# A hybrid mLSTM and S5 layer on eight cores: order of the work between the value stage and the output projection, and filler matmuls in two waits of TensorE

**Trace summary.** The page is one execution under the profiler, slowest core; times in us unless marked ns, Lnnn a source line. Parts: engine busy times, 40 slices in busy tenths (PEclk is TensorE's granted clock), DMA queues, the critical chain, the costliest instruction groups (busy, mean ns, idle before and its releaser), DMA issues.

```text
span 909.3 us, 12514 instructions; the slowest of 8 cores (902.8 to 909.3 us)
## 1 busy us (share of the span) xinstructions
PE 861.8 (95%) x5006; PEld 624.5 (69%) x5006; DVE 609.9 (67%) x705; ACT 540.8 (59%) x716; POOL 247.2 (27%) x339
## 2 busy tenths in 40 slices
PE   3899999999999989898999999999999999999995
PEld 3799989877777657666646866666666666666653
DVE  2734233344246397583887589899988989898775
ACT  3633412542354443237868478978887778887764
POOL 1002931593569799993010000000000000000001
PEclk9899989999999999998999899999999999999998
DMA  9856443243443287998999879999999999999993
GB/s 240 141 75 71 48 49 70 61 103 82 105 94 70 59 156 137 190 195 263 315 289 344 303 259 339 347 346 328 344 344 347 332 344 344 322 344 349 347 325 109
DMA packets 62716, 202.92 MB, mean 223 GB/s; under 512 B 17149, under 2 KB 19457, under 8 KB 48738
## 3 DMA queue, kind: packets, MB, share of 16 engines
q1 hardware_dynamic: 59782, 199.20, 75.3%
q0 software_dynamic: 608, 1.78, 0.6%
q10 hardware_dynamic: 2268, 1.14, 0.5%
HBM read 200.27 MB, written 1.83 MB: 222 GB/s over the span
## 4 chain that ended last, share of the span: by engine, by line
PE 82%; DVE 8%; DMA 6%; ACT 2%; issue 1%; POOL 0%; SPq 0%; POOLq 0%; ACTq 0%; DVEq 0%
PE psum L1261 36%; PE psum L748 23%; PE psum L720 4%; PE psum L759 4%; DMA raw<-in_w_down 3%; PE psum L772 2%; DVE lo L1757 2%; DMA raw<-in_w_in 2%; DVE lo L1776 1%; PE psum L1275 1%; PE psum L842 1%; PE psum L831 1%; DMA g_rows<-in_g_post_ffn 1%; PE psum L854 1%; PE psum L900 1%
## 5 line engine op out<-in xcount | busy, mean ns | idle before, releaser
L1772 DVE SCALAR_TENSOR_TENSOR lo<-raw,g_col,hi 128x1024 fp32r<-128x1024 f32 x192 | 219.8, 1192 | 24.4 <-ACT hi L1321 21.6
L1321 ACT ACTIVATE hi<-raw,g_col 128x1024 fp32r<-128x1024 f32 x192 | 196.5, 1074 | 43.2 <-PE psum L1261 43.0
L1757 DVE SCALAR_TENSOR_TENSOR lo<-raw,g_col,hi 128x512 fp32r<-128x512 f32 (+1 forms) x96 | 112.3, 1209 | 120.9 <-ACT hi L1303 67.4
L1776 DVE TENSOR_TENSOR lo<-raw,hi 128x1024 fp32r<-128x1024 f32 x128 | 150.2, 1219 | 27.2 <-ACT hi L1324 26.9
L1324 ACT ACTIVATE hi<-raw 128x1024 fp32r<-128x1024 f32 x128 | 128.3, 1054 | 44.9 <-PE psum L1261 22.3
L748 PE MATMUL psum<-hi,xt_hi 128*128 128x512 f32 x320 | 133.5, 417 | 10.1 <-DVE lo L1757 10.1
L1261 PE MATMUL psum<-hi,ht_hi 128*80 128x512 f32 x352 | 139.3, 396 | 1.5 <-ACT sg L1711 1.5
L1261 PE MATMUL psum<-lo,ht_hi 128*80 128x512 f32 x352 | 139.0, 395 | 0.0
L1261 PE MATMUL psum<-hi,ht_lo 128*80 128x512 f32 x352 | 139.0, 395 | 0.0
L748 PE MATMUL psum<-hi,xt_lo 128*128 128x512 f32 x320 | 128.8, 403 | 0.0
L748 PE MATMUL psum<-lo,xt_hi 128*128 128x512 f32 x320 | 128.8, 402 | 0.0
(11 more groups left out here) (421 smaller groups left out, 1248.1 us busy)
## 6 DMA issues: line engine op xcount, KB each, us to landing
raw<-in_w_down SPq DMA_DIRECT2D x44, 1024.0 KB, 26.9
raw<-in_w_in SPq DMA_DIRECT2D x64, 512.0 KB, 7.0
raw<-in_w_gate SPq DMA_DIRECT2D x32, 1024.0 KB, 12.9
raw<-in_w_up SPq DMA_DIRECT2D x32, 1024.0 KB, 15.3
raw<-in_w_out SPq DMA_DIRECT2D x16, 1024.0 KB, 10.6
raw<-in_w_gate SPq DMA_DIRECT2D x16, 768.0 KB, 21.6
raw<-in_w_up SPq DMA_DIRECT2D x16, 768.0 KB, 20.4
xrow<-in_x_rows SPq DMA_DIRECT2D x4, 1024.0 KB, 12.0
```

What stands on the lines that cost most here:

```text
L1321: act.activation(hi_of(n)[:, half], raw_of(n)[:, half], ACT.Copy, scale=g_col[:, k:k + 1]).then_inc(hi_ready, 1)
L1757: m = dve.scalar_tensor_tensor(out=lo_of(n)[:, cols], in0=raw_of(n)[:, cols], scalar=g_col[:, k:k + 1], in1=hi_of(n)[:, cols].bitcast(F32) ...
L1772: dve.scalar_tensor_tensor(out=lo_of(n)[:, half], in0=raw_of(n)[:, half], scalar=g_col[:, k:k + 1], in1=hi_of(n)[:, half].bitcast(F32), op ...
L1776: dve.tensor_tensor(lo_of(n)[:, half], raw_of(n)[:, half], hi_of(n)[:, half].bitcast(F32), ALU.subtract).then_inc(lo_ready, 1)
```

**Starting point.**

- device time, median of 3 runs: 919.22 us
- lowest of the runs: 916.55 us
- profiled execution: 911.38 us
- its span, slowest core (core 7): 909.3 us
- spans of the 8 cores: 902.8 to 909.3 us
- busy: TensorE, VectorE, ScalarE, GpSimd: 861.8, 609.9, 540.8, 247.2 us
- one low part of 128x1024 on VectorE (line 1776), mean: 1219 ns
- mean granted TensorE clock, core 7: 0.978
- HBM read and written: 200.27 MB and 1.83 MB

**Computes.**

```python
D_MODEL, SEQ, DEC_BATCH, DEC_SEQ = 2048, 512, 8, 16
A_HEADS, A_DV, A_DQK = 4, 256, 128
D_A = D_B = 1024; D_FF = 5632

def mlstm_chunk(c0, n0, m0, q, k, v, li, lf):
    ...
    s = jnp.einsum('bthd,bshd->bhts', q, k) * jnp.exp(dmat - m_t[..., None])
    g_inter = jnp.exp(inter - m_t)
    num = jnp.einsum('bhts,bshv->bthv', s, v) + jnp.einsum('bht,bhvd,bthd->bthv', g_inter, c0, q)
    den = jnp.sum(s, axis=-1) + g_inter * jnp.einsum('bhd,bthd->bht', n0, q)
    h = num / maximum(abs(den), exp(-m_t))
    ...

def s5_chunk(...):
    ...
    y = (jnp.einsum('gip,blgp->blgi', c_re, s_re)
         - jnp.einsum('gip,blgp->blgi', c_im, s_im) + d_skip * u)

def token_mixers(h, ...):
    proj = h @ p['w_in']
    ...
    hn = hs * lax.rsqrt(jnp.mean(hs * hs, axis=-1, keepdims=True) + EPS) * g_mh
    out_a = (hn * jax.nn.sigmoid(og)).reshape(bt, seqlen, D_A)
    z = jax.nn.gelu(ys)
    gate = jax.nn.sigmoid((z.astype(h.dtype) @ p['w_glu'] + p['b_glu']).astype(f32))
    out_b = z * gate
    mix = jnp.concatenate([out_a, out_b], axis=-1) @ p['w_out']
    return mix, states

def layer(x, ...):
    hm = rmsnorm(x, p['g_pre_mix'])
    mix, st = token_mixers(hm, ...)
    x = x + rmsnorm(mix, p['g_post_mix'])
    hf = rmsnorm(x, p['g_pre_ffn'])
    ff = (jax.nn.silu(hf @ p['w_gate']) * (hf @ p['w_up'])) @ p['w_down']
    return x + rmsnorm(ff, p['g_post_ffn']), st
```

**Patch.**

- The converted parts of the first two w_glu units are made inside the value stage, half by half, since the value loop no longer stops two units short. The high slots of the later units move to other addresses for that, and so do the places of the 15 raw slots and the events that their first loads wait for.
- On TensorE the S5 outputs move from behind the key scores to behind the value products, into PSUM banks 0 and 1, and the transposed old state is made in two halves, in banks 0 and 1. The transposed keys 0 and 1 move from ahead of the w_glu units to behind the first of them.
- ScalarE takes the exponentials ahead of the output gates, and loads the table of Gelu with a small activation. Gelu of z, its high part and its low part are made in two halves, and a w_glu unit waits for its half alone.
- VectorE makes the decay and the scaled queries ahead of z, and the chain of the heads (reciprocal, mean) stands ahead of or between low parts.
- The transposes of the last row tile, in one piece before, are put behind four tiles of the first unit, a quarter each.
- `keep_running` gives TensorE matmuls of the identity with itself, whose results nobody reads: 12 in the wait ahead of the first unit, 9 in the wait ahead of the transposes for the feed-forward stage.

The diff, with blank lines left out:

```diff
--- before.py
+++ after.py
@@ -79,8 +79,8 @@
 RAW1, HI1, RAW3, HI3 = 3, 2, 15, 3
-RAW3_PLACE = [5, 6, 7, 2, 0, RAW1, 1, RAW1 + 1, 8]
-RAW3_AFTER = [U_V + 8, U_V + 10, U_V + 13, U_GLU - 2, U_GLU - 1, U_GLU - 1] + [U_GLU] * (RAW3 - 9)
+RAW3_PLACE = [5, 6, 7, 2, 0, 1, 8]
+RAW3_AFTER = [U_V + 8, U_V + 10, U_V + 13, U_GLU - 2, U_GLU - 1] + [U_GLU] * (RAW3 - 8)
 DEAD_X = {26: U_GLU, 28: U_GLU + 1, 31: U_GLU + 2}
@@ -249,10 +249,10 @@
     hi1 = [at(f"hi1_{s}", [P, UNIT], RING + 8 * KB * (RAW1 + s), F32R) for s in range(HI1)]
-    raw3_at = [RING + 8 * KB * place for place in RAW3_PLACE] + [M + (9.5 + 8 * HI3) * KB, S + 8 * KB, S, XT + 48 * KB, M + 53 * KB, M + 61 * KB]
+    raw3_at = [RING + 8 * KB * place for place in RAW3_PLACE] + [M + 33.5 * KB, S, S + 8 * KB, M + 9.5 * KB, M + 17.5 * KB, XT + 48 * KB, M + 53 * KB, M + 61 * KB]
     raw3 = [at(f"raw3_{s}", [P, UNIT], place) for s, place in enumerate(raw3_at)]
     lo3 = [at(f"lo3_{s}", [P, UNIT], place, F32R) for s, place in enumerate(raw3_at)]
-    hi3 = [at(f"hi3_{s}", [P, UNIT], M + 9.5 * KB + 8 * KB * s, F32R) for s in range(HI3)]
+    hi3 = [at(f"hi3_{s}", [P, UNIT], place, F32R) for s, place in enumerate((RING + 24 * KB, RING + 32 * KB, M + 25.5 * KB))]
     def raw_of(n):
         return (raw1 if n < U_GLU else raw3)[raw_slot(n)]
@@ -606,14 +606,17 @@
                 if U_GLU <= n < U_GLU + len(RAW3_AFTER):
                     sp.wait_ge(unit_done, RAW3_AFTER[n - U_GLU])
-                    if raw_slot(n) == 9:
-                        sp.wait_ge(y_done, BLOCKS)
-                    elif raw_slot(n) == 10:
-                        sp.wait_ge(pt_ready, 1)
+                    if raw_slot(n) == 7:
+                        sp.wait_ge(own_states, 1)
+                    elif raw_slot(n) == 8:
                         sp.wait_ge(arg_done, 2)
                         sp.wait_ge(m_stored, 32)
+                    elif raw_slot(n) == 9:
+                        sp.wait_ge(pt_ready, 1)
+                        sp.wait_ge(y_done, BLOCKS)
                 elif n in RAW3_JOIN and n < U_FFN:
                     sp.wait_ge(ob_ready, 2)
@@ -690,11 +693,17 @@
             def parts_of(n):
                 return hi_of(n), lo_of(n)
-            def transpose_rows(t):
-                pe.wait_ge(diag_ready, t + 1)
+            def keep_running(bank, count):
+                for _ in range(count):
+                    pe.matmul(psum[:, bank, 0:P], ident[:], ident[:], start=True, stop=True)
+            def transpose_rows(t, quarters=range(4)):
+                if quarters[0] == 0:
+                    pe.wait_ge(diag_ready, t + 1)
                 n = ROWS[t]
-                for q in range(4):
+                for q in quarters:
                     if t >= 2:
                         pe.wait_ge(tr_lo, 4 * (t - 2) + q + 1)
                     for k in range(4):
@@ -903,6 +912,8 @@
+            pe.wait_ge(tr_lo, 4 * (PT - 1) - 2)
+            keep_running(1, 12)
             pe.wait_ge(tr_lo, 4 * PT)
             for n in range(U_S5, U_V):
                 group = min(n // 4, 2)
@@ -916,8 +927,8 @@
                             m.then_inc(row_tile, 1)
                         if t % 2:
                             side_task(n, 2 * i + t // 2)
-                        if (n, i, t) == (0, 0, 1):
-                            transpose_rows(PT)
+                        if n == 0 and (i, t) in ((0, 1), (0, 2), (0, 3), (1, 0)):
+                            transpose_rows(PT, (4 * i + t - 1,) if i == 0 else (3,))
                     if n == 0:
                         continue
                     if n in (4, U_KQ) and i == 0:
@@ -1057,9 +1068,10 @@
             def s5_outputs():
                 pe.wait_ge(own_states, 1)
-                pe.wait_ge(og_ready, 2)
                 for k in range(BLOCKS):
-                    out = psum[:, 7 * (k // 4), TO * (k % 4):TO * (k % 4 + 1)]
+                    if k % 4 == 0:
+                        pe.wait_ge(cts_ready, 2 + k // 4)
+                    out = psum[:, k // 4, TO * (k % 4):TO * (k % 4 + 1)]
                     for r in range(2):
                         for q in range(BP):
                             pair = BP * k + q
@@ -1084,15 +1096,15 @@
                         part_ends(m, half)
             key_exponents()
             key_scores()
-            s5_outputs()
             stream_scores()
+            def turn_old_state(half, bank):
+                for b in range(H * half, H * (half + 1)):
+                    m = pe.transpose(psum[:, bank, P * (b % 4):P * (b % 4 + 1)], c0_old[:, b, :], ident[:])
+                m.then_inc(c0_turned, 1)
             pe.wait_ge(c0_loaded, 16)
-            for b in range(2 * H):
-                if b == H:
-                    pe.wait_ge(z_in, 1)
-                m = pe.transpose(psum[:, 6 + b // 4, P * (b % 4):P * (b % 4 + 1)], c0_old[:, b, :], ident[:])
-            m.then_inc(c0_turned, 1)
+            turn_old_state(0, 0)
             pe.wait_ge(pt_ready, 1)
@@ -1106,6 +1118,8 @@
             pe.wait_ge(pt_ready, 2)
             pe.wait_ge(qg_ready, 1)
+            turn_old_state(1, 1)
+            s5_outputs()
             pe.wait_ge(cts_ready, 3)
             for pair in range(H // 2):
                 for part in range(2):
@@ -1126,17 +1140,17 @@
                     m = pe.transpose(psum[0:n, 6 + t % 2, P * h:P * (h + 1)], kk[:, h, P * t:P * t + n], ident[:])
                 m.then_inc(kt_done, 1)
-            turn_keys(0)
-            turn_keys(1)
             pe.wait_ge(em_ready, 1)
             for n in range(U_GLU, U_OUT):
                 c, j = divmod(n - U_GLU, 2)
-                if n == U_GLU:
-                    pe.wait_ge(z_lo_ready, 1)
+                if n < U_GLU + 2:
+                    pe.wait_ge(z_lo_ready, n - U_GLU + 1)
                 row_unit(n, psum[0:TO, c, :], (z_hi, z_lo), slice(0, TO), 4 * j, j == 0, j == 1
                          ).then_inc(unit_done, 1)
+                if n == U_GLU:
+                    pe.wait_ge(og_ready, 2)
+                    turn_keys(0)
+                    turn_keys(1)
             turn_keys(2)
             turn_keys(3)
@@ -1215,6 +1229,8 @@
             m.then_inc(cs_done, 1)
+            pe.wait_ge(mix_normed, 4)
+            keep_running(3, 9)
             pe.wait_ge(diag_ready, TT + 1)
             for k in range(KT):
                 m = pe.matmul(psum[:, k // 4, TO * (k % 4):TO * (k % 4 + 1)], xres[:, P * k:P * (k + 1)], hid_diag[:],
@@ -1289,6 +1305,11 @@
             def hi_half(n, i):
+                if n >= U_GLU:
+                    act.wait_ge(raw_loaded(n), 16 * raw_use(n))
+                    act.wait_ge(*part_done(n - HI1, i))
+                    act.activation(hi_of(n)[:, HALVES[i]], raw_of(n)[:, HALVES[i]], ACT.Copy).then_inc(hi_ready, 1)
+                    return
                 act.wait_ge(raw1_loaded[raw_slot(n)][i], 16 * raw_use(n))
                 if n >= HI1:
                     act.wait_ge(*part_done(n - HI1, i))
@@ -1310,7 +1331,7 @@
                     hi_half(n, 1)
                     return
                 act.wait_ge(raw_loaded(n), 16 * raw_use(n))
-                if U_GLU <= n < U_GLU + HI3:
+                if n == U_GLU + HI3 - 1:
                     act.wait_ge(y_done, BLOCKS)
                 elif n >= U_GLU + HI3:
@@ -1516,7 +1537,6 @@
                                    psum[first:first + ROWS[t], V_BANK[t], :].rearrange("p (h v) -> p h v", h=2),
                                    ACT.Copy).then_inc(v_stored, 1)
-                more = n + 2 < U_GLU
                 if (kind, u) == ("v", 0):
                     act.activation(q_row[:], psum[0:RQ, 7, :], ACT.Copy).then_inc(q_evac, 1)
                     for k in range(H - 1):
@@ -1569,15 +1589,14 @@
                     act.wait_ge(unit_done, U_V + VO_ORDER.index(("v", 5)) + 1)
                     act.dma_start(c0_old[:], a["state_mlstm_c"][0, 0].rearrange("h (v p) d -> p (h v) d", v=2)
                                   ).then_inc(c0_loaded, 16)
-                elif more:
+                else:
                     hi_half(n + 2, 0)
                 if (kind, j) == ("v", 3):
                     act.wait_ge(ones_ready, 1)
                     for t in range(PT):
                         act.wait_ge(v_tile, PT * c + t + 1)
                         value_evac(t)
-                if more:
-                    hi_half(n + 2, 1)
+                hi_half(n + 2, 1)
                 if (kind, j) == ("v", 3):
                     act.wait_ge(unit_done, n + 1)
                     value_evac(PT)
@@ -1587,12 +1606,6 @@
                     act.dma_start(o["m_p"], r_m[:, SEQ - 1:SEQ]).then_inc(m_stored, 16)
                     act.dma_start(o["m_s"], r_m[:, T - 1:T]).then_inc(m_stored, 16)
-            act.wait_ge(unit_done, U_GLU)
-            for c in range(2):
-                act.activation(og[0:TO, 2 * c, :], psum[0:TO, 6 + c, 0:DV], ACT.Sigmoid)
```

(76 more changed lines are left out.)

**Predicted.** TensorE was taken to bound the kernel until the feed-forward stage, where the weight stream runs level. Gains of 2 + 3 + 2.5 + 1.5 = 9 us, 8 taken to pass, gave 911 us, between 901 and 920.

**After the run.** The edit hardly moved the run time (-0.34%).

The changed kernel takes 915.48 us (median of 19 runs, 913.24 to 925.76); the kernel before, 919.79 us beside it. Some executions, 6 of these 19 of the kernel before, take up to 9% longer, and the ratios compare the others alone, so they are not the quotients of the medians given. The ratio is 0.9966, with a 95% interval of 0.9954 to 0.9978, so 0.34% or 3.1 us were won (2.0 to 4.2 us), where 8.2 us were forecast.

What follows compares the result with a forecast made beforehand.

Steps and rivals of the forecast that it cites:

- The step that failed: Weight stream ahead of the feed-forward stage: about 9 us of idle time to give up, so 8 of TensorE's 9 us pass.
- The start: First 12 us, granted clock 0.72, a loss of 3.4 us: dummy matmuls and spread transposes give back 2 us.
- Moving the S5 outputs: Behind the value products, with exponentials ahead of output gates: wins about half of the stall and clock loss there, 3 us.
- converting two w_glu units earlier: From 436 to 459 us: four low parts of 1.2 us leave VectorE's queue, z chain and output units start earlier, 2.5 us.
- The nine fillers ahead of the feed-forward stage: 16 us at clock 0.68, a loss of 5.1 us: nine dummies fill only the end of that wait, 1.5 us.
- The feared way to the slower side: S5 outputs and z behind value products: issue stall only moves, later buffers delay stream 8 us, ending 927 us; no own chance.

**Why the prediction was wrong in size.**

**The main cause.** The change saves TensorE about 9 us, but the kernel only 3.1 us (ratio 0.9966, and 0.34% of 919.79 us is 3.1), because the feed-forward stage can't run faster than its weights arrive. The same extra products were put into that stage of both kernels, so that TensorE is slower than the stream (the TensorE-bound pair, in what follows): the kernel before then took 973.03 us and the changed one 964.04 us, a difference of 9.0 us. With the stage as it is (the plain pair), TensorE's busy time from 533 to 868 us fell from 332.8 to 327.9 us, as means of the eight cores of the two profiled executions, while the DMA share stayed 1.00. TensorE now waits there for weights, 4.9 us more.

**The step that failed** is the last one of the prediction: it set the 9 us that TensorE would win against 9 us of idle time of the stream, and let 8 pass, where 3.1 passed. Idle time of the stream, read from the DMA share, is not free for use one for one. In the changed kernel the share from 512 to 528 us rose from 0.61 to 0.98, and from 436 to 459 us from 0.87 to 0.97, 5.9 and 2.3 us of transfer time regained. But from 421 to 436 us it fell from 1.00 to 0.77, 3.5 us lost (these are the slowest cores; as means of the eight cores 5.3 and 3.1 us were regained and 1.5 us lost). One of the early loads waits for the S5 outputs, which now begin 10 us later (416.9 and 426.9 us, means of eight cores), and the loads behind it in SyncE's queue wait with it: 5.0 us in the kernel before (core 7, first line), 8.0 us in the changed one (core 0, second line), from 412 to 440 us.

```profile
SPq L611 <- PE psum L1067: 5.0, 1, 5.0
```

```profile
SPq L619 <- PE psum L1079: 8.0, 1, 8.0
```

Counted in bytes the stream regained less than its share says. From 411 to 533 us, as means of the eight cores, the share rose from 0.90 to 0.96, more than 7 us of 122, but the rate only from 299 to 310 GB/s: 1.3 MB more, which is 3.9 us at the 340 GB/s that the kernel before moved at share 1.00. That is near the 3.1 us that were won. The rate inside the feed-forward stage may count too: at share 1.00 the profiled executions moved 340 GB/s before and 337 GB/s after, 0.9% of 335 us, or 3 us. These are single executions, and that of the kernel before was an unusually fast one, so the 3 us are not a cost of the change that is shown. That the stream takes the gain is shown; how its loss divides between the late loads and the rate is not. A kernel with the S5 outputs put back ahead was to tell, but it also made TensorE wait 3.7 us for the old state, and left the share at 0.66 from 422 to 434 us.

The Trainium skill, "HBM Reference", Specifications (TRN2), says that with both cores of a memory domain streaming each gets about 358 GB/s. The traces of the kernel before and the changed one show 336 to 341 GB/s a core over the 335 us at share 1.00 with all eight cores at it, below that figure; the measured rate is the one to reckon with.

**The sum of TensorE's gains came out at the measured 9.0 us by luck: its terms missed in both directions.** They were forecast at 2, 5.5 and 1.5 us and came out at 0.6, 4.4 and 4.2 us.

- The start (12 filler matmuls ahead of the first unit, and the transposes of the last row tile spread) was put at 2 us. The granted clock did go from 0.72 to 1.00 between 35 and 47 us, but from the first tile product to the key exponents the mean of the cores fell only from 377.8 to 377.2 us in the TensorE-bound pair, 0.6 us, and did not fall in the plain pair (376.8 and 378.2 us). Between 341 and 411 us TensorE waits for loads of w_in and their conversions, and these waits move by more than the gain from one execution to the next. (From 36 to 412 us they come to 5.8 and 7.4 us in the two traces of the kernel before, plain and with extra products, and to 7.5 and 7.1 us in those of the changed one, means of eight cores.)
- Moving the S5 outputs was put at 3 us, and converting two w_glu units earlier at 2.5 us. The way from the key exponents to the first w_glu product fell by 4.5 us, and by 5.1 us in the TensorE-bound pair; the way from there to the state of the keys rose by 0.7 to 0.8. So the two gave 4.4 us in the TensorE-bound pair, 1.1 less than forecast. The stall of 3.58 us inside the small score products vanished wholly instead of by half, and the granted clock from 421 to 436 us rose from 0.77 to 1.00 (0.80 to 0.96 as means of the eight cores). What was wrong was that VectorE would be relieved in the output projection: it is still busy for 21.54 of 23 us there, and TensorE still waits 1.28 and 1.35 us. That TensorE comes earlier and so fills the room that the two units left is the likely reason; no run shows it by itself.
- The nine fillers ahead of the feed-forward stage were put at 1.5 us and gave 4.2: the turning fell from 6.1 to 3.7 us and the first products ran at a higher clock, 1.8 us more. They were thought to fill only the end of the wait, but they ran from 511.10 to 513.37 us, which is all of it. With these fillers, those at the start and the spread transposes as the only change, the clock from 512 to 528 us was 1.00 for 0.68. The Trainium skill, "TensorE: Matmul & The Clock Gate", What's actually happening, says that the default state is throttled and that activity releases it. By that rule filler work whose result nobody reads is as good as real work, and the trace agrees.

**The feared way to the slower side.** The prediction named a stall that only moves and a stream held back by 8 us. The stall did not move but ended. The stream was held back between 421 and 436 us, by 3.5 us of share on the slowest core and 1.5 us as the mean of eight, and not by 8; and the new order without fillers still won 4.1 us (913.05 us for 917.10).

**The parts and the whole.** The fillers and spread transposes alone took 912.52 us and the new order alone 913.05 us, beside 917.10 us. Their gains of 4.6 and 4.1 us add up to 8.7 us, near the 9.0 of the TensorE-bound pair. The whole gave 3.1 us in 19 runs and about 5.3 us in a second measurement (911.93 for 917.28 us; the gain is uncertain by 1.1 us). So each part alone seems to go through nearly in full (what each gives to a TensorE-bound kernel was not measured), and with both the stream is the limit. From the other side: with the S5 outputs back ahead TensorE came to the feed-forward stage 6.7 us later and the kernel took only about 2 us more. That kernel is also about 3.3 us faster than the kernel before, though TensorE enters the stage no earlier in it (521.2 us for 520.0); why is open.

**What to carry to other kernels.**

Where the engine and the load stream run level, a gain ahead of that stage is worth only what the stream can be started or kept going earlier: follow the first load that waits for a buffer through the new order, and count what its pauses are worth in bytes, not in busy share. To learn what an engine gained apart from that, make it clearly the slower one in both kernels, by the same extra work, and take the difference. And take the end of a trace for a measure only when its own time lies within the timed runs.

**What the runs showed of the hardware that was not expected.**

- Behind a long row of very small matmuls TensorE stalled with nothing to wait for that the trace shows. In the kernel before, 64 score products and 128 S5 products stand one behind the other, and a few instructions later each of the eight cores stood for 3.0 to 3.6 us, put down to issue, between two matmuls of one loop. The same holds with the fillers alone (0.7 to 3.4 us) and with the extra feed-forward products (2.6 to 3.8 us). With the S5 outputs put back ahead, four cores stalled so for 1.2 to 2.7 us, and the four others waited inside the row for GpSimd, 4.3 to 5.0 us, and had no such stall. In the four traces with the S5 outputs behind the value products no core has it. This fits the length of the row as the cause, but other things moved with it, and no run changes the length alone. What it waits for, the trace does not say; that instructions come late is a guess.
- Nine matmuls of the identity (eighteen recorded instructions of 128x128) in a wait of 2.2 us that was there anyway raised the granted clock of the 16 us from 512 us on from 0.68 to 1.00 (0.70 to 0.99 as means of the eight cores), and the transposes and first products behind them took about 4 us less.
- The DMA share is not a count of bytes. From 411 to 533 us it rose from 0.90 to 0.96, by 7%, while the rate rose from 299 to 310 GB/s, by 4%; and at a share of 1.00 over 335 us the kernel before and three traces of changed ones moved 340, 337, 338 and 338 GB/s (means of eight cores).
